# One joint gather per token step in a sparse-expert layer, with slots, weights and value product by fours

### What is the reference?

```python
def peer_block(xc, w_query, sub_keys, expert_u, expert_v):
    ...                                    # product-key search -> eid, g : (C, 128)
    u = expert_u[eid]                      # (C, 128, 1024)
    act = jax.nn.gelu(jnp.einsum('cd,ced->ce', xc, u).astype(jnp.float32))
    return jnp.einsum('ce,ced->cd', (g * act).astype(xc.dtype), expert_v[eid])
```

### Which lines change?

The host joins the two tables, so that row e of `expert_uv` is row e of `expert_u` followed by row e of `expert_v` (8 KB). One indirect DMA per token fetches both. There are ten slots of 8 KB per partition in place of eight and eight of 4 KB; a slot is held from its gather to the value product of its block, and slots come free by fours. A block is four tokens in place of eight, for gelu, gates, selector and value product. The special case at the end, in which u slots were lent to the last v rows, goes. Indices and gates are kept for four tiles in a ring (`RING`) in place of all nine, and the router waits until a tile is used up before it writes over it. The residual tile has no buffer of its own: it is loaded into `sums` (for the last tile into `xn`), and the final norm of a tile comes later in the next tile. The arena of the other stages is 170 words smaller.

```diff
-TB = 8
+TB = 4
...
-U_SLOTS = 8
-V_SLOTS = 8
+SLOTS = 10
+RING = 4 * P
...
-        self.idx, self.gate = sb("idx", [P, NTOK], I32), sb("gate_r", [P, NTOK])
-        self.u_rows, self.v_rows = sb("u_rows", [P, U_SLOTS, D]), sb("v_rows", [P, V_SLOTS, D])
+        self.idx, self.gate = sb("idx", [P, RING], I32), sb("gate_r", [P, RING])
+        self.rows = sb("uv_rows", [P, SLOTS, 2 * D])
...
-                if n >= U_SLOTS:
-                    pool.wait_ge(self.dot_done, n - U_SLOTS + 1)
+                if n >= SLOTS and (n - SLOTS) % TB == 0:
+                    pool.wait_ge(self.rows_free, TB * ((n - SLOTS) // TB + 1))
                 nc.gpsimd.indirect_dma_start(
-                    self.u_rows[:, n % U_SLOTS, :], None, a["expert_u"][0],
-                    bass.IndirectOffsetOnAxis(ap=self.idx[:, n:n + 1], axis=0)).then_inc(self.u_landed[n % U_SLOTS], 16)
-            if b >= 0 and t % GROUPS == GROUPS - 1:
-                first = TB * b + t - GROUPS + 1
...
-                elif first >= V_SLOTS:
-                    pool.wait_ge(self.v_free, first + GROUPS - V_SLOTS)
-                for n in range(first, first + GROUPS):
-                    rows, landed = self.value_slot(n)
-                    nc.gpsimd.indirect_dma_start(
-                        rows, None, a["expert_v"][0],
-                        bass.IndirectOffsetOnAxis(ap=self.idx[:, n:n + 1], axis=0)).then_inc(landed, 16)
+                    self.rows[:, n % SLOTS, :], None, a["expert_uv"],
+                    bass.IndirectOffsetOnAxis(ap=self.idx[:, n % RING:n % RING + 1], axis=0)).then_inc(self.landed[n % SLOTS], 16)
...
-            if b >= 0 and t % GROUPS == GROUPS - 1:
-                self.combine(pe, b, t)
+            if b >= 0 and t == 0:
+                self.combine(pe, b)
...
+    def combine(self, pe, b):
+        nc, k, fresh = self.nc, b // BB, b % BB == 0
+        pe.wait_ge(self.w_ready, b + 1)
         for half in range(0, D, HALF):
             if fresh and k:
                 pe.wait_ge(self.acc_read, 2 * (k - 1) + half // HALF + 1)
-            for g in range(GROUPS):
...
+            for g in range(TB):
+                last = nc.tensor.matmul(self.acc[g * BAND:(g + 1) * BAND, half:half + HALF], self.w_sel[:, b % 2, g, :],
+                                        self.rows[:, (TB * b + g) % SLOTS, D + half:D + half + HALF],
+                                        start=fresh, stop=(b % BB == BB - 1))
+        last.then_inc(self.rows_free, TB)
...
-                dve.wait_ge(self.u_landed[n % U_SLOTS], 16 * (n // U_SLOTS + 1))
+                dve.wait_ge(self.landed[n % SLOTS], 16 * (n // SLOTS + 1))
+                u = self.rows[:, n % SLOTS, 0:D]
                 nc.vector.tensor_tensor_reduce(
-                    out=self.u_rows[:, n % U_SLOTS, :], in0=self.u_rows[:, n % U_SLOTS, :], in1=self.xb[:, n // BAND % 2, :],
+                    out=u, in0=u, in1=self.xb[:, n // BAND % 2, :],
...
+        if r >= RING // P:
+            act.wait_ge(self.tok.w_ready, QB * (r - RING // P + 1))
...
-ARENA = 26400
+ARENA = 26230
...
+    laid["expert_uv"] = _np.concatenate([_np.asarray(laid.pop(x))[0] for x in ("expert_u", "expert_v")], axis=1)
```

More of the change, by code:

```diff
@@ L1730 @@
 STEPS = TB * (NB + 1)
-LENT = NTOK - TB
-U_SLOTS = 8
-V_SLOTS = 8
+SLOTS = 10
+RING = 4 * P
 TOPK = 16
@@ L1752, in __init__ @@
         sb, sem = s.sb, s.sem
-        self.idx, self.gate = sb("idx", [P, NTOK], I32), sb("gate_r", [P, NTOK])
-        self.u_rows, self.v_rows = sb("u_rows", [P, U_SLOTS, D]), sb("v_rows", [P, V_SLOTS, D])
+        self.idx, self.gate = sb("idx", [P, RING], I32), sb("gate_r", [P, RING])
+        self.rows = sb("uv_rows", [P, SLOTS, 2 * D])
         self.xn, self.sums = sb("xn_tile", [P, D]), sb("sums", [P, D])
-        self.resid, self.y_out, self.gfin = sb("resid", [P, D]), sb("y_out", [P, D]), sb("gfin", [P, D])
+        self.y_out, self.gfin = sb("y_out", [P, D]), sb("gfin", [P, D])
         self.dots, self.acts, self.share, self.stat = (
@@ L1760, in __init__ @@
         self.xb, self.acc = s.ps("xb", [P, 2, D]), s.ps("y_acc", [P, D])
-        self.u_landed = [sem(f"u_landed{i}") for i in range(U_SLOTS)]
-        self.v_landed = [sem(f"v_landed{i}") for i in range(V_SLOTS // GROUPS)]
+        self.landed = [sem(f"rows_landed{i}") for i in range(SLOTS)]
         self.xn_landed, self.resid_landed, self.gfin_landed, self.out_landed = (
             sem(x) for x in ("xn_landed", "resid_landed", "gfin_landed", "out_landed"))
-        self.xb_ready, self.dot_done, self.v_free = sem("xb_ready"), sem("dot_done"), sem("v_free")
+        self.xb_ready, self.dot_done, self.rows_free = sem("xb_ready"), sem("dot_done"), sem("rows_free")
         self.gelu_done, self.share_ready, self.w_ready = sem("gelu_done"), sem("share_ready"), sem("w_ready")
@@ L1777, in span @@
         return [(x // TB - 1, x % TB) for x in steps]
[L1779 to L1782, removed]
     def pool_to(self, pool, upto):
@@ L1816, in sp_begin @@
         sp.dma_start(self.gfin[:], self.a["g_final"].unsqueeze(0).to_broadcast((P, D))).then_inc(self.gfin_landed, 16)
-        self.load_tile(sp, self.far.x_res, self.resid, self.resid_landed, 0)
     def sp_to(self, sp, upto):
@@ L1825, in sp_to @@
                 self.load_tile(sp, self.far.x_norm, self.xn, self.xn_landed, tile + 1)
-            if b >= QB and TB * (b % QB) + t == 13:
+            if b >= QB and TB * (b % QB) + t == 6:
+                tile = b // QB - 1
+                sp.wait_ge(self.y_summed, P // BAND * (tile + 1))
+                self.load_tile(sp, self.far.x_res, self.sums, self.resid_landed, tile)
+            if b >= QB and TB * (b % QB) + t == 26:
                 tile = b // QB - 1
@@ L1829, in sp_to @@
                 sp.dma_start(a["y_prompt"][tile * P:(tile + 1) * P, :], self.y_out[:]).then_inc(self.out_landed, 16)
-                self.load_tile(sp, self.far.x_res, self.resid, self.resid_landed, tile + 1)
     def sp_end(self, sp):
+        sp.wait_ge(self.xb_ready, NTOK // BAND)
+        self.load_tile(sp, self.far.x_res, self.xn, self.resid_landed, PT)
         sp.wait_ge(self.y_ready, PT + 1)
@@ L1903, in act_to @@
             at = TB * (b % QB) + t
-            if b >= QB and at == 8:
+            if b >= QB and at == 21:
                 self.square(act, b // QB - 1)
-            if b >= QB and at == 10:
+            if b >= QB and at == 23:
                 self.root(act, b // QB - 1)
@@ L1912, in take_sums @@
     def take_sums(self, act, k):
-        act.wait_ge(self.v_free, BAND * (k + 1))
+        act.wait_ge(self.rows_free, BAND * (k + 1))
         for half in range(0, D, HALF):
@@ L1950, in dve_to @@
                     dve.wait_ge(self.xb_ready, n // BAND + 1)
-                dve.wait_ge(self.u_landed[n % U_SLOTS], 16 * (n // U_SLOTS + 1))
+                dve.wait_ge(self.landed[n % SLOTS], 16 * (n // SLOTS + 1))
+                u = self.rows[:, n % SLOTS, 0:D]
                 nc.vector.tensor_tensor_reduce(
-                    out=self.u_rows[:, n % U_SLOTS, :], in0=self.u_rows[:, n % U_SLOTS, :], in1=self.xb[:, n // BAND % 2, :],
+                    out=u, in0=u, in1=self.xb[:, n // BAND % 2, :],
                     scale=1.0, scalar=0.0, op0=ALU.mult, op1=ALU.add, accum_out=self.dots[:, t:t + 1]).then_inc(self.dot_done, 1)
             at = TB * (b % QB) + t
-            if b >= QB and at == 7:
+            if b >= QB and at == 20:
                 self.add(dve, b // QB - 1)
-            if b >= QB and at == 9:
+            if b >= QB and at == 22:
                 self.mean(dve, b // QB - 1)
-            if b >= QB and at == 11:
+            if b >= QB and at == 24:
                 self.scale(dve, b // QB - 1)
@@ L1963, in dve_to @@
                 if b >= 1:
-                    dve.wait_ge(self.v_free, TB * b)
+                    dve.wait_ge(self.rows_free, TB * b)
                 dve.wait_ge(self.gelu_done, ub + 1)
-                nc.vector.tensor_tensor(self.share[:], self.acts[:], self.gate[:, TB * ub:TB * (ub + 1)],
+                nc.vector.tensor_tensor(self.share[:], self.acts[:], self.gate[:, TB * ub % RING:TB * ub % RING + TB],
                                         ALU.mult).then_inc(self.share_ready, 1)
@@ L1975, in add @@
         dve.wait_ge(self.resid_landed, 16 * (tile + 1))
-        self.nc.vector.tensor_tensor(self.y_out[0:rows, :], self.y_out[0:rows, :], self.resid[0:rows, :],
+        resid = self.xn if tile == PT else self.sums
+        self.nc.vector.tensor_tensor(self.y_out[0:rows, :], self.y_out[0:rows, :], resid[0:rows, :],
                                      ALU.add).then_inc(self.added, 1)
@@ L2128, in act_spread @@
         act.wait_ge(self.turned, NG * r + g + 1)
-        blocks = 1 if r == PT else 4
+        if r >= RING // P:
+            act.wait_ge(self.tok.w_ready, QB * (r - RING // P + 1))
+        blocks, first = 1 if r == PT else 4, P * r % RING
         for x, held in enumerate((self.tok.gate, self.tok.idx)):
```

(4 more changed lines are left out.)

### What does the profiler show before the change?

The page is one execution under the profiler, slowest core; times in us unless marked ns, Lnnn a source line. Parts: engine busy times, 40 slices in busy tenths (PEclk is TensorE's granted clock), DMA queues, the critical chain, the costliest instruction groups (busy, mean ns, idle before and its releaser), DMA issues.

```text
span 3370.6 us, 28708 instructions
## 1 busy us (share of the span) xinstructions
PE 2039.1 (60%) x8758; PEld 802.2 (24%) x8758; DVE 2152.6 (64%) x5536; ACT 707.2 (21%) x1341; POOL 2070.8 (61%) x2144
## 2 busy tenths in 40 slices
PE   5989466574888577645684656435643564355443
PEld 2444232231554133311231212101200121011000
DVE  5253788987576576623464968755875677568653
ACT  2361222222233244301220211101210121011001
POOL 0200377776667666733565777777777777777774
PEclk9989787786899777866697878656866777677656
DMA  3342599999999999999999999999999999999997
GB/s 113 123 171 81 220 383 391 395 373 404 397 419 419 415 418 378 375 393 369 412 403 421 419 406 419 419 420 420 419 416 420 419 413 415 420 419 409 410 419 296
DMA packets 347556, 1251.33 MB, mean 371 GB/s; under 512 B 43258, under 2 KB 49402, under 8 KB 343052
## 3 DMA queue, kind: packets, MB, share of 16 engines
q0 software_dynamic: 304128, 1107.43, 81.8%
q1 hardware_dynamic: 43276, 142.07, 11.2%
HBM read 1219.39 MB, written 29.96 MB: 371 GB/s over the span
## 4 chain that ended last, share of the span: by engine, by line
POOL 24%; DMA 19%; DVE 17%; PE 14%; issue 12%; ACT 3%; DVEq 0%; ACTq 0%; POOLq 0%
POOL v_rows L1806 13%; POOL u_rows L1793 11%; DMA u_rows<-expert_u,idx 8%; DMA v_rows<-expert_v,idx 8%; DVE u_rows L1952 7%; PE y_acc L1878 4%; PE pair L1562 2%; PE pair L2085 1%; PE pair L599 1%; DMA arena<-cache_kT 1%; DMA arena<-cache_v_old 1%; PE pair L1030 1%; PE pair L1009 1%; DVE arena L2213 1%; DVE arena L1115 1%
## 5 line engine op out<-in xcount | busy, mean ns | idle before, releaser
L1952 DVE CUSTOM_DVE_ANT_0 u_rows<-u_rows,xb 128x1024 f32<-128x1024 f32 x1056 | 1272.2, 1215 | 589.1 <-DMA u_rows<-expert_u,idx 575.2
L1793 POOL DMA_INDIRECT u_rows<-expert_u,idx x1056 | 1017.8, 964 | 670.6 <-issue 266.1
L1878 PE MATMUL y_acc<-v_rows,w_sel 128*32 128x512 f32 x4192 | 790.5, 888 | 917.0 <-DMA v_rows<-expert_v,idx 868.1
L1806 POOL DMA_INDIRECT v_rows<-expert_v,idx x1048 | 1015.1, 969 | 472.6 <-issue 309.3
L1878 PEld LDWEIGHTS y_acc<-v_rows,w_sel 128*32 128x32 f32 x4192 | 150.0, 140 | 1411.0 <-issue 865.5
L2085 PE MATMUL pair<-arena 128*128 128x512 f32 x576 | 284.0, 629 | 0.0
L1910 ACT ACTIVATE acts<-dots 128x8 f32<-128x8 f32 x132 | 27.4, 208 | 862.0 <-DVE dots L1952 861.4
L599 PE MATMUL pair<-arena 128*128 128x272 f32 (+1 forms) x576 | 151.4, 421 | 2.0 <-DVEq L770 1.8
L2085 PEld LDWEIGHTS pair<-arena 128*128 128x128 f32 x576 | 108.6, 202 | 174.3 <-issue 174.3
L2113 PE MATMUL pair<-arena,selx 128*128 128x64 f32 x264 | 56.2, 380 | 123.7 <-DVE arena L2235 94.9
L599 PEld LDWEIGHTS pair<-arena 128*128 128x128 f32 x576 | 109.4, 192 | 51.0 <-issue 29.8
(11 more groups left out here) (297 smaller groups left out, 2466.6 us busy)
## 6 DMA issues: line engine op xcount, KB each, us to landing
u_rows<-expert_u,idx POOLq DMA_INDIRECT x1056, 10.8
v_rows<-expert_v,idx POOLq DMA_INDIRECT x1048
arena<-w_in_tiles SPq DMA_DIRECT2D x32, 512.0 KB, 5.6
arena<-w_query_by_group SPq DMA_DIRECT2D x8, 2048.0 KB, 19.9
arena<-cache_kT SPq DMA_DIRECT2D x8, 1792.0 KB, 16.1
arena<-cache_v_near SPq DMA_DIRECT2D x8, 1024.0 KB, 11.0
arena<-x_prompt SPq DMA_DIRECT2D x12, 512.0 KB, 7.4
arena<-cache_v_old SPq DMA_DIRECT2D x8, 768.0 KB, 11.9
```

Source lines behind the costliest of these rows:

```text
L1793: nc.gpsimd.indirect_dma_start(self.u_rows[:, n % U_SLOTS, :], None, a["expert_u"][0], bass.IndirectOffsetOnAxis(ap=self.idx[:, n:n + 1], ...
L1806: nc.gpsimd.indirect_dma_start(rows, None, a["expert_v"][0], bass.IndirectOffsetOnAxis(ap=self.idx[:, n:n + 1], axis=0)).then_inc(landed, 16)
L1878: last = nc.tensor.matmul(self.acc[g * BAND:(g + 1) * BAND, half:half + HALF], self.w_sel[:, b % 2, n, :], self.value_slot(TB * b + n)[0][ ...
L1952: nc.vector.tensor_tensor_reduce(out=self.u_rows[:, n % U_SLOTS, :], in0=self.u_rows[:, n % U_SLOTS, :], in1=self.xb[:, n // BAND % 2, :], ...
```

### How fast was the old version?

| | before |
|---|---|
| median of 3 runs | 3380.09 us (3375.27 to 3380.36) |
| span of the profiled execution | 3370.6 us |
| PE, DVE, ACT, POOL busy | 60%, 64%, 21%, 61% of the span |
| moved by DMA | 1251.33 MB, of which the gathers 1107.43 MB |
| mean rate | 371 GB/s over the span |

### What was predicted before the run?

From about 500 us on the DMA engines were taken to bound the kernel, with GpSimd's issues second at the same height. 3380 - 45 (packets) + 10 (block ends) = 3345 us, 3300 to 3410 us in 8 of 10 cases.

### Faster or slower?

Run time went up by 3.0%.

| | before | after |
|---|---|---|
| median | 3379.06 us (3375.27 to 3380.36, 4 runs) | 3476.76 us (3471.68 to 3484.34, 4 runs) |
| ratio to before, 95% interval | | 1.0295 [1.0277, 1.0313] |
| span of the profiled execution | 3370.6 us | 3475.1 us |
| PE, DVE, ACT, POOL busy | 60%, 64%, 21%, 61% | 59%, 63%, 22%, 30% |
| moved by DMA, mean rate | 1251.33 MB, 371 GB/s | 1251.22 MB, 360 GB/s |

The account below looks back on a forecast made before the run.

Parts of the forecast that it names:

- Six tokens, 15 us, in flight while a block goes through in some 6 to 8 us, so the queue should seldom drain: Gather queue: ten slots freed by fours leave 15 us in flight during a block's dot, gelu, weights and product.
- Halving the packets is worth a third of 150 us: DMA gathers: halving the small packets saves at most 150 us if they cost as much as rows; about 45 taken.
- GpSimd's limit goes, but the DMA's own stays: Gather issue: GpSimd needs 1.25 us where a token's transfer needs 2.5 us, so only the DMA still limits.
- Perhaps 10 us from 132 more block ends: Block ends: about 1.08 us VectorE idle and 0.17 us work each; 10 us shows at 500 to 750 us.
- Strongest way to the slower side: the short ring drains while other stages delay the product, 3430 to 3500 us: Large packets gain nothing; 100 to 130 block ends exposed, 1.25 us each: 3500 us worst, 3430 if a third; slower 0.25.

### Why was the prediction wrong?

The prediction was 3345 us, 35 us faster; the kernel became 97.7 us slower, 3476.8 us. The quiet stretch below is that of tokens 512 to 1055, where only the routing of the late tiles runs beside the token loop.

**The main cause is how long rows stay in their slots: 62.6 us.** In the changed kernel a joint slot is let go only when its block has passed dot, gelu, weights and product, and beside the other stages each of these waits in its engine's order behind steps of that stage. With the rows at a multiple of 256 bytes in both kernels (aligned), putting separate u and v rings back (u let go at its dot, v fetched a block later, all else as changed) took the kernel from 3452.6 to 3390.0 us, and the time between 500 and 1900 us in which the gather queue moved nothing (gaps of over half a microsecond) from 90.6 to 2.6 us. With the packets alike as well (4 KB, and both 96 bytes past such a multiple, as in the change as made), joint slots took 3511.3 us and two rings 3437.0 us, 74.4 us less. Moving the rows of the changed kernel to a multiple of 256 bytes took it from 3476.8 to 3452.6 us: 24.1 us. What is left with rings and address both put back is 3390.0 against 3377.0 us: 13 us for blocks of four and the other small edits. The three add up to the 99.8 us between 3476.8 and 3377.0 us, the kernel before as it ran beside these experiments. The split depends on the order: taken first, at the shifted address, the rings are worth 39.8 us and the address then 46.9 us, since it costs more for 4 KB rows.

**"Six tokens, 15 us, in flight while a block goes through in some 6 to 8 us, so the queue should seldom drain": this step failed.** This was the cover given to ten joint slots that come free by fours. The 6 to 8 us is right for the quiet stretch, where the trace has 5.6 us from the landing of a block's last row to the end of its product on average and 7.8 us at most, and where the rate held, 419 against 418 GB/s. It was then used for the stages that share the engines. There (tokens 30 to 454) the mean is 14.3 us and the longest 47.2 us, and 30 of 106 blocks took longer than the 15 us of cover. The queue did drain: between 500 and 1900 us the gather queue moved nothing for 91.9 us, before for 6.0 us. GpSimd waited for the product 105 times between 500 and 1900 us, 894.7 us in all and up to 44.6 us at once, and the DMA share fell from 1.01 to 0.95 and 0.92. Room and holding should have been compared per token (means of tokens 30 to 454): 25% more room per partition, but 8 KB held for 30.2 us in place of 4 KB for 19.6 us and 4 KB for 19.3 us, 55% more. With two slots fewer the kernel took 3585.5 us. With u and v in rings of the same 80 KB, u freed at its dot and twelve slots for v, it took 3452.7 us where joint slots filled by two gathers took 3511.3 us (rows at the shifted address in both). So 58.7 of those 74.4 us go when u is let go at its dot, though v is still fetched a block earlier than before. As v then also has two tokens more of cover, which part of the 62.6 us comes from holding u and which from fetching v early was not separated.

**"Halving the packets is worth a third of 150 us", about 45 us: over-sized, and hidden at first.** The bound took a gather's sixteen small packets to cost as much as rows. In the trace's packet records of the quiet stretch (2100 to 3000 us) they take 9 ns each:

```
                                 4-byte    4 KB row   8 KB row    (median ns of a packet)
before, aligned                     9         159
two rings, shifted by 96 bytes      9         162
two rings, aligned                  9         159
after, shifted by 96 bytes          9                    312
eight joint slots, shifted          9                    309
after, aligned                      9                    309
```

An 8 KB packet is 9 ns shorter than two of 4 KB when aligned, and the quiet stretch of tokens 512 to 1055 took 1374.2 us in place of 1381.3 us: 7 us won there, where most of the predicted 45 us should have come. Whether they come from the packets or from the halved issues was not separated. In the change as made, the shifted address took that back (1384.8 us).

**"GpSimd's limit goes, but the DMA's own stays": right, and the limit was worth little.** GpSimd was busy for 30% of the span in place of 61%, and with aligned rows the quiet stretch moved 424 in place of 418 GB/s. Fetching each joint slot by two gathers cost 35 us more than by one, 3511.3 against 3476.8 us at the same shifted address, but no slower refill after a stall shows in it: tokens 0 to 512, where the stalls are, took 12.7 us less with two gathers, and the quiet stretch 39.7 us more. Most of the latter is the shift, which costs the quiet stretch 37.0 us with 4 KB rows in two rings and 10.6 us with 8 KB rows, 26.4 us less.

**"Perhaps 10 us from 132 more block ends": about the right size, as far as is known.** With two rings at an aligned address, blocks of four and all the other small edits together cost 13 us; the block ends were not run alone.

**"Strongest way to the slower side: the short ring drains while other stages delay the product, 3430 to 3500 us": the right mechanism, at a price that fits by luck.** It was priced at 1.25 us for each of 100 to 130 extra block ends. The runs show the loss in waits for slots, 62.6 us, and 24.1 us from the address, which the price did not hold. All ways to a slower kernel together were given a quarter of the chance, because the cover was judged from the quiet stretch.

**What was not seen at all** is that the arena, made 170 words smaller for the new slots, moved the rows off a multiple of 256 bytes. The smaller arena is in the diff; the address costs 24 us with joint rows and 47 us with rows in two rings.

### What carries over to other kernels?

Before joining two transfers into one buffer, multiply bytes by the time they are held, for each part, in the stage where the consumer is slowest, and compare that with the room: a part that could be let go early or fetched late pays the other part's holding time. Cover in the quiet stretch says nothing of the stages whose engines are shared in program order. And where a kernel is bound by DMA, look up the byte addresses of the destination after every change of a tile's size.

### What did the runs show of the hardware?

A destination 96 bytes past a multiple of 256 slowed gathers that were otherwise the same: in the quiet stretch the median 4 KB packet went from 159 to 162 ns and the rate from 418 to 407 GB/s, the median 8 KB packet from 309 to 312 ns and the rate from 424 to 419 GB/s. The Trainium skill, "DMA: Bandwidth & Descriptors", section "How a descriptor splits into AXI transactions", says that a descriptor which does not start at a multiple of 256 bytes begins at the boundary below, and that the extra bytes still cost beats of 32 bytes. By it a 4 KB row shifted by 96 bytes takes 131 beats in place of 128 and an 8 KB row 259 in place of 256, an estimate of 2.3% and 1.2%. In size the median packet times agree, with 1.9% and 1.0%, and the rates with 2.6% and 1.2%. Packet by packet they do not: with aligned rows 99% of the packets take 159 or 309 ns, with shifted rows 32% of the 4 KB and 21% of the 8 KB packets still do, while a tenth take at least 168 and 319 ns. With eight joint slots, shifted too but moving 394 GB/s, 75% of the packets took 309 ns. So the shift does not add a fixed time to every packet, and what makes some of them longer stays open. The page tells it of fetched bytes; here nothing but the size of the arena was edited, which moves the destinations in SBUF.

The 4-byte packets that end a gather took 9 ns each, beside 159 ns for a 4 KB row, so halving their number could save little.
